# Strassen's seven products for the square output projections and the down projections

**Profiler page.** How to read it: one execution, slowest core, us unless ns; L and a number is a source line. 1 busy time by engine, 2 the same in 40 slices (tenths; PEclk the granted TensorE clock), 3 DMA queues, 4 the chain that set the end, 5 groups by cost and what they waited for, 6 DMA issues and landing times. The chain is left out here.

```text
span 3714.9 us, 66257 instructions
## 1 busy us (share of the span) xinstructions
PE 3390.4 (91%) x27064; PEld 2167.6 (58%) x27064; DVE 1286.1 (35%) x2824; ACT 896.6 (24%) x1671; POOL 486.9 (13%) x598
## 2 busy tenths in 40 slices
PE   6999999999998998999989679988988899999984
PEld 2557545555555575787445379975573456565543
DVE  1214143343001443344038744433242433333324
ACT  2123032222002242222021423334222122222211
POOL 0000022221000001333010000000000133333320
PEclk9999999999999999999999689999998999999997
DMA  5330124311111102542211000001112599999996
GB/s 217 121 109 30 42 105 166 147 57 54 47 48 56 46 7 102 210 165 88 78 67 52 0 3 4 4 23 51 46 42 68 211 353 355 357 365 351 355 388 227
DMA packets 98205, 484.34 MB, mean 130 GB/s; under 512 B 16978, under 2 KB 21106, under 8 KB 54592
## 3 DMA queue, kind: packets, MB, share of 16 engines
q1 hardware_dynamic: 81456, 442.88, 32.2%
q0 software_dynamic: 16528, 38.25, 3.1%
HBM read 466.11 MB, written 31.46 MB: 134 GB/s over the span
## 5 line engine op out<-in xcount | busy, mean ns | idle before, releaser
L918 PE MATMUL psum<-arena 128*128 128x384 f32 (+1 forms) x2464 | 678.5, 436 | 15.5 <-ACT arena L515 10.0
L918 PEld LDWEIGHTS psum<-arena 128*128 128x128 f32 x2464 | 466.9, 190 | 232.1 <-issue 35.8
L629 PE MATMUL psum<-arena 128*128 128x512 f32 x1088 | 514.5, 599 | 28.3 <-PEq L899 15.2
L3426 PE MATMUL psum<-arena 128*64 128x256 f32 x3072 | 352.6, 378 | 15.3 <-DMA arena<-exp_w_in 14.4
L3426 PEld LDWEIGHTS psum<-arena 128*64 128x64 f32 x3072 | 231.9, 134 | 160.9 <-issue 53.9
L629 PEld LDWEIGHTS psum<-arena 128*128 128x128 f32 x1088 | 207.8, 191 | 191.7 <-issue 178.2
L1037 DVE SCALAR_TENSOR_TENSOR arena<-arena 128x511 f32<-128x511 f32 (+1 forms) x264 | 177.0, 713 | 138.1 <-ACT arena L1015 135.0
L874 DVE SCALAR_TENSOR_TENSOR arena<-psum,arena 128x512 f32<-128x512 f32 (+1 forms) x56 | 36.3, 672 | 538.3 <-PE psum L631 291.7
L439 POOL TENSOR_TENSOR arena<-arena 128x512 f32<-128x512 f32 x44 | 55.9, 1270 | 1225.7 <-POOLq L605 1004.8
L989 ACT ACTIVATE arena<-psum 128x384 f32<-128x384 f32 (+1 forms) x176 | 76.7, 436 | 522.2 <-PE psum L918 521.9
L3440 PE MATMUL psum<-arena 128*64 128x512 f32 x768 | 185.3, 601 | 1.1 <-DMA arena<-exp_w_in 1.1
(11 more groups left out here) (514 smaller groups left out, 4975.9 us busy)
## 6 DMA issues: line engine op xcount, KB each, us to landing
arena<-exp_w_in SPq DMA_DIRECT2D x207, 1024.0 KB, 10.7
arena<-w_mod_r_in SPq DMA_DIRECT2D x72, 1024.0 KB, 7.9
arena<-w_ffn_up_in SPq DMA_DIRECT2D x44, 1024.0 KB, 4.8
arena<-w_ffn_down_in SPq DMA_DIRECT2D x16, 1408.0 KB, 6.1
arena<-w_in_in SPq DMA_DIRECT2D x35, 512.0 KB, 3.5
arena<-yrows SPq DMA_DIRECT2D x8, 2048.0 KB, 16.4
arena<-w_even_in_in SPq DMA_DIRECT2D x17, 512.0 KB, 3.5
arena<-w_qkv_in SPq DMA_DIRECT2D x12, 512.0 KB, 3.5
```

The source lines that it names most:

```text
L629: mm = pe.matmul(ps[:, 2 * b, :], lhsT, src[:, k, 0:LAT], start=(k == 0), stop=(k == kt - 1))
L918: return pe.matmul(pair_bank(ps, q, x, h), feed.weights(m, q, x)[:, k, :], b.moving(x)[:, k, :], start=(k == 0 and x in (1, 2, 7)), stop=( ...
L3426: mm = pe.matmul(ps[64 * c:64 * c + 64, 0, 0:256], xt[u][:, k, :], wgu[w][:, k, :, c * P:(c + 1) * P], start=(k == 0), stop=(k == KD - 1))
```

**Timings so far.**

| what | value |
| --- | --- |
| time, median of 3 runs | 3718.96 us (3718.44 to 3719.78) |
| profiled execution: time, span | 3716.73 us, 3714.9 us |
| TensorE matmul busy | 3390.4 us, 91% of the span |
| VectorE, ScalarE, GpSimd busy | 1286.1, 896.6, 486.9 us |
| mean granted TensorE clock | 0.957 of full speed |
| matmuls of `project` over 512 columns (L629) | 1088, 514.5 us busy |
| matmuls of `project` over 256 columns (L631) | 480, 143.9 us busy |

**Reference program.**

```python
# first_block, even layer (768 tokens), then odd layer (512 tokens)
x = x + g1 * (concatenate([fourier, gla]) @ w_even_out)    # 1024 x 1024
x = x + g2 * ((silu(g) * v) @ w_ffn_down[0])               # 2816 x 1024
x = x + g1 * (attention @ w_att_out)                       # 1024 x 1024
x = x + g2 * ((silu(g) * v) @ w_ffn_down[1])               # 2816 x 1024
# second_block (512 tokens)
x = x + g1 * (concatenate([y_rw_lat, y_hg_lat], axis=-1) @ w_out)   # 1024 x 1024
```

**Modification.** The five stages call `join` in place of `project`. The square projections use `Pairs`, with the weights of two output tiles in one transfer of 1 MB and two such pairs resident; the down projections use the new `DownPairs`, which keeps a pair in four pieces of 704 KB, each in one of eight places of the arena, with the place of every piece and sum laid out per pair. For the first down projection one place lies over two tables of constants (`rw_masks`, `rst64`), which are read again from DRAM at the end of that stage, and the next stage waits for them. The weights are laid out in pairs ahead of the launch, as those of the up projections are.

```diff
--- before.py
+++ after.py
@@ -123,33 +123,46 @@
         big = m["at"](BIG, 20, T)
         H = m["at"](BIG, KF, T)
+        free = BIG + 20000
+        parts = (free + 2 * T, free + 2 * T + T // 2, (free + 3 * T, free + 3 * T + P))
+        def halves(n):
+            return Halves(m, m["A"], KD // 2, n, NRM_RT, NRM_XN, free)
         evi = Feed(nc, "evi", io["w_even_in"], KD, 3)
         first_modulations(nc, m, io, evi)
         tables = {n: nc.alloc_semaphore("fft_" + n) for n in ("dft", "tab")}
         even_in(nc, m, io, evi, Norm(m, T, 0, (0, 0)), tables, Mods(m, io, [1, 2], [OFF["W"] + 3 * KD * P], [6, 7]))
         fourier(nc, m, tables)
-        evo = Feed(nc, "evo", io["w_even_out"], KD)
+        evo = Pairs(nc, "evo", io["w_even_out"])
         gla_scan(nc, m, evo)
         gla_out(nc, m)
         up = Pairs(nc, "up0", io["w_ffn_up"][0])
-        project(nc, m, "evo", evo, m["A"], [T] * KD, residual(m, T, 0, 2), squares=T, then=up)
-        down = Feed(nc, "dn0", io["w_ffn_down"][0], KF)
+        join(nc, m, "evo", evo, halves(T), T, 0, 2, parts, then=up)
+        A, W, over, unit = OFF["A"], OFF["W"], BIG + KF * T, KF * P // 2
+        down = DownPairs(nc, "dn0", io["w_ffn_down"][0], (W, W + unit, W + 2 * unit, W + 3 * unit, OFF["rw_masks"], A + 3 * unit,
+                                                          NRM_XN, NRM_XN + unit))
+        copies = (OFF["rows"], A + 4 * unit, (A + 4 * unit + T // 2, over + 6 * unit))
         spare = [BIG + (KF + 4) * T + u * MOD_PASS for u in range(2)]
         ffn_up(nc, m, 0, T, up, Norm(m, T, 1, (0, 3)), down, Mods(m, io, [3, 4, 5], spare, [6, 7]))
         qkv = Feed(nc, "qkv", io["w_qkv"], KD)
-        project(nc, m, "dn0", down, H, [T] * KD, residual(m, T, 0, 5), squares=T, then=qkv)
-        qkv_in(nc, m, io, qkv, Norm(m, T, 2, (1, 0)))
-        ato = Feed(nc, "ato", io["w_att_out"], KD)
+        b = Halves(m, H, KF // 2, T, over, over + 3 * unit, A)
+        tables = {"rwt": nc.alloc_semaphore("rw_tables")}
+        join(nc, m, "dn0", down, b, T, 0, 5, copies, then=qkv, also=lambda sp, s: reload_tables(sp, m, io, down, s, tables))
+        qkv_in(nc, m, io, qkv, Norm(m, T, 2, (1, 0)), tables)
+        ato = Pairs(nc, "ato", io["w_att_out"])
         attention(nc, m, io, ato)
         up = Pairs(nc, "up1", io["w_ffn_up"][1])
-        project(nc, m, "ato", ato, m["A"], [LAT] * KD, residual(m, LAT, 1, 2), squares=LAT, then=up)
-        down = Feed(nc, "dn1", io["w_ffn_down"][1], KF)
+        join(nc, m, "ato", ato, halves(LAT), LAT, 1, 2, parts, then=up)
+        down = DownPairs(nc, "dn1", io["w_ffn_down"][1], (W + unit, W + 2 * unit, W + 3 * unit, A, W, A + unit, A + 2 * unit,
+                                                          A + 3 * unit))
         ffn_up(nc, m, 1, LAT, up, Norm(m, LAT, 3, (1, 3)), down, Mods(m, io, [6, 7, 8], spare, [6, 7]))
         rwp = Feed(nc, "rwp", io["w_in_2"][0:15], KD)
         ctx = {"ctx": nc.alloc_semaphore("ctx2")}
-        project(nc, m, "dn1", down, H, [LAT] * KD, residual(m, LAT, 1, 5), squares=LAT, then=rwp,
-                also=lambda sp: load_ctx(sp, m, io, ctx), gain=COL["gfin"], ctx=ctx)
+        b = Halves(m, H, KF // 2, LAT, over, over + 2 * unit, over + 4 * unit)
+        join(nc, m, "dn1", down, b, LAT, 1, 5, (OFF["rows"], A + 4 * unit, (over + 6 * unit,)), then=rwp,
+             also=lambda sp, s: load_ctx(sp, m, io, ctx), gain=COL["gfin"], ctx=ctx)
         gates, masks = {"gw": nc.alloc_semaphore("rw_gw")}, {"mk": nc.alloc_semaphore("rw_mk")}
         rwkv_in(nc, m, rwp, TwoNorms(m, 4, (2, 0), COL["gfin"]), lambda sp: load_rwkv_gates(sp, m, io, {**gates, **masks}))
@@ -159,11 +172,10 @@
         rwkv_out(nc, m, io, hgp)
         hgrn_in(nc, m, hgp, Norm(m, T, 4, (2, 0), kept=True))
         hgrn_scan(nc, m)
-        out = Feed(nc, "out", io["w_out_2"], KD)
+        out = Pairs(nc, "out", io["w_out_2"])
         hgrn_out(nc, m, io, out)
         early = {n: nc.alloc_semaphore("rou_" + n) for n in ("w", "wsg", "wsd")}
-        project(nc, m, "out", out, m["A"], [LAT] * KD, residual(m, LAT, 2, 2), squares=LAT,
-                also=lambda sp: router_tables(sp, m, io, early))
+        join(nc, m, "out", out, halves(LAT), LAT, 2, 2, parts, also=lambda sp, s: router_tables(sp, m, io, early))
         norm_only(nc, m, "n7", Norm(m, LAT, 5, (2, 3)))
         router(nc, m, io, early)
         experts(nc, m, io)
@@ -446,6 +458,69 @@
         pool.wait_ge(s["mm"], self.made[p, 2])
         pool.wait_ge(s["ws"], 4 * p + 2)
         pool.tensor_tensor(a12, a12, self.piece(m, p, 5), SUB).then_inc(s["ws"], 1)
+class DownPairs(Pairs):
+    KH = KF // 2
+    PLACES = ((4, 0, 1, 2, 5, 6), (3, 7, 4, 6, 1, 5), (2, 0, 3, 5, 4, 1), (6, 7, 2, 1, 3, 4))
+    def __init__(self, nc, name, w, places):
+        self.w, self.n, self.unit, self.places = w, w.shape[0], self.KH * P, places
+        self.sems = {f"w{u}": nc.alloc_semaphore(f"{name}_w{u}") for u in range(8)}
+        self.order = [(p, x) for p in range(self.n) for x in (1, 2, 6, 7, 5, 4, 3)]
+        self.made = {job: j + 1 for j, job in enumerate(self.order)}
+    def piece(self, m, p, j):
+        return m["at"](self.places[self.PLACES[p][j]], self.KH, P)
+    def load(self, m, e, p, j):
+        u = self.PLACES[p][j]
+        e.dma_start(m["at"](self.places[u], self.unit), self.w[p][:, j * self.unit:(j + 1) * self.unit]
+                    ).then_inc(self.sems[f"w{u}"], 16)
+    def arrived(self, e, p, j):
+        u = self.PLACES[p][j]
+        e.wait_ge(self.sems[f"w{u}"], 16 * sum(u in at[0:4] for at in self.PLACES[0:p + 1]))
+    def behind(self, m, e, feed, mm):
+        for j in range(4):
+            lo = self.places[self.PLACES[0][j]] - OFF["W"]
+            if 0 <= lo < 2 * KF * P:
+                e.wait_ge(mm, feed.last_over(lo, lo + self.unit))
+            self.load(m, e, 0, j)
+    def rest(self, m, e, s):
+        for p in range(1, self.n):
+            for j, back, x in ((0, 2, 4), (1, 2, 3), (2, 1, 1), (3, 1, 6)):
+                if p >= back:
+                    e.wait_ge(s["mm"], self.made[p - back, x])
+                if back == 1:
+                    e.wait_ge(s["ws"], 4 * p - 3 + j)
+                self.load(m, e, p, j)
+    def last_over(self, lo, hi):
+        n = self.n
+        ends = {self.PLACES[p][j]: self.made[p, x] for p in range(n)
+                for j, x in ((0, 1), (1, 3), (2, 7), (3, 4), (4, 5), (5, 6))}
+        return max(count for u, count in ends.items()
+                   if 0 <= self.places[u] - OFF["W"] < min(hi, 2 * KF * P) and self.places[u] - OFF["W"] + self.unit > lo)
+    def sums(self, pool, m, s, p):
+        a11, a21, a22, s1, s2 = (self.piece(m, p, j) for j in (0, 2, 3, 4, 5))
+        for j in (0, 2, 3):
+            self.arrived(pool, p, j)
+        if p:
+            pool.wait_ge(s["mm"], self.made[p - 1, 7])
+        pool.tensor_tensor(s1, a21, a22, ADD).then_inc(s["ws"], 1)
+        if p:
+            pool.wait_ge(s["mm"], self.made[p - 1, 5])
+        pool.wait_ge(s["ws"], 4 * p + 1)
+        pool.tensor_tensor(s2, s1, a11, SUB).then_inc(s["ws"], 1)
+        pool.tensor_tensor(a21, a11, a21, SUB).then_inc(s["ws"], 1)
 class Halves:
@@ -1113,6 +1188,14 @@
             for k in range(KD):
                 dve.scalar_tensor_tensor(X[:, k, 0:LAT], X[:, k, 0:LAT], m["cols"][:, gain + k:gain + k + 1], root,
                                          MUL, MUL).then_inc(s["x"], 1)
+def reload_tables(sp, m, io, feed, s, tables):
+    sp.wait_ge(s["mm"], feed.made[feed.n - 1, 6])
+    sp.wait_ge(s["ws"], 4 * feed.n)
+    for name in ("rw_masks", "rst64"):
+        sp.dma_start(m[name], io[name]).then_inc(tables["rwt"], 16)
 def load_ctx(sp, m, io, sems):
@@ -1612,11 +1695,11 @@
             ("vt", 1), ("q", 4), ("q", 5), ("q", 6), ("q", 7)]
-def qkv_in(nc, m, io, feed, norm):
-    st, s = stage(nc, "qkv", Norm.SEMS + "tab mm sq sm krt kr rope fin wide kn vc vt vo qrt own", feed.sems)
+def qkv_in(nc, m, io, feed, norm, tables):
+    st, s = stage(nc, "qkv", Norm.SEMS + "tab mm sq sm krt kr rope fin wide kn vc vt vo qrt own", {**feed.sems, **tables})
     ps, at, cols = m["ps"], m["at"], m["cols"]
     dst = at(BIG, 12, T)
     cos, sin = at(QK_COS, LAT), at(QK_SIN, LAT)
@@ -1641,6 +1724,7 @@
             sp.dma_start(cos, io["rope_cos"]).then_inc(s["tab"], 16)
             sp.dma_start(sin, io["rope_sin"]).then_inc(s["tab"], 16)
             feed.rest(m, sp, s["mm"])
+            sp.wait_ge(s["rwt"], 32)
         @block.tensor
         def _(pe):
@@ -3651,13 +3735,13 @@
         "w_even_in": tiles(np.concatenate([w[:, 2048:2064], np.zeros((D, P - 16), w.dtype), w[:, 512:1536], w[:, 0:512],
                                            w[:, 1536:2048]], axis=1)),
-        "w_gla_gate": x["w_gla_gate"][0], "w_even_out": tiles(x["w_even_out"][0]),
-        "w_qkv": np.roll(tiles(x["w_qkv"][0]), 4, axis=0), "w_att_out": tiles(x["w_att_out"][0]),
```

(6 more changed lines are left out.)

**Outcome.** The kernel now needs 1.8% less time.

The changed kernel takes 3649.6 us (3648.2 to 3650.7) against 3718.7 us before (3717.7 to 3719.8): ratio 0.9819, 95% interval 0.9807 to 0.9830, 69 us less. The profiled execution has a span of 3646.4 us.

The account below looks back on a forecast made before the run. TensorE's matmul streaming was taken to bound the five changed projections; an eighth less of about 571 us saves 71.4 us, less 2 to 3 us allowed for losses, giving 3650 us, range 3645 to 3663.

Parts of the forecast that it names:

- The pace: Five changed projections: half-width matmuls stream at the old cost, 1.68 ns a column, as the up projections' 384-column products do.
- The sum: Five changed stages: streaming falls by an eighth, 28.4 + 18.9 + 10.3 + 6.9 + 6.9 = 71.4 us, all on the path.
- the first pair's sums in the down stages: Two GpSimd weight sums, about 9.2 us, against 9.4 or 14.2 us of two sum-free products; VectorE's first two sums 9.6 us.
- the slow start: Slower streaming after the stage boundary, one of the losses within the 2 to 3 us allowed.
- The small allowances: Single copies in the 512-column square stages, one of the losses within the 2 to 3 us allowed.
- The allowance of 2 to 3 us: Loss allowed for first-pair waits, slower streaming after the stage boundary and single copies in the 512-column square stages.
- The slower end: Loads, sums and products over shared places serialise, over 9 us in each of eight down pairs, near 3725 us; slower 0.02.

**Why the prediction was right in its sum, and which term was mis-sized.**

**The main cause.** The kernel is 69 us faster because TensorE streams seven products, each over half of k and half of the columns, where it streamed the equal of eight, in five stages that TensorE bounds. With an eighth product put back, whose result nobody reads, and all else of the change kept, the kernel took 3718.4 us, ratio 0.9998 to the kernel before: the gain is gone to within its interval.

**The pace.** The prediction took the tile periods of the down projections, 1.68 ns a column, and assumed the same for narrower matmuls, since the up projections showed 18.08 us for 28 products of 384 columns. It holds: a down pair takes 49.75 us over 768 columns (49.79 by that rate). Over 512 columns it took 33.32 us instead of 33.07, so there the narrower matmul costs 0.8% more per column, 1.0 us over the four pairs.

**The sum.** 71.4 us of streaming were forecast, 2 to 3 us of loss allowed, 3650 us named. The five stages shrank by 68.1 us, the time is 3649.6 us. With only the square projections changed the kernel took 3696.0 us, so these bring 23.1 us (24.1 forecast) and the down projections, by what is left, 46 (47.3 forecast).

**The step that was mis-sized: the first pair's sums in the down stages.** The prediction counted GpSimd's two weight sums (9.2 us, as an upper estimate) and VectorE's first two source sums (9.6 us, at 4224 elements) side by side, as if neither engine slowed the other. In the first pair both engines have work at once and take turns. The weight sums took 14.9 us in the first down stage (7.50 and 7.37 us, where one takes 3.16 alone) and 11.7 us in the second; VectorE's two took 12.0 and 9.1 us. When VectorE was made to wait until two weight sums were done, these took 3.15 and 3.17 us. So 9.2 us was no upper bound, and the sums did not fit behind the 9.4 us of the second down's first two products.

The Trainium skill, "SBUF — State Buffer", section "SBUF: two separate sides", states that of a VectorE instruction with two SBUF inputs and a GpSimd instruction that reads SBUF the one that starts first gets the shared port pair for its whole length, and the other fully blocks. The trace agrees: a 5.93 us VectorE sum ends 2.95 us after the GpSimd sum that was running at its start, against 3.09 us alone.

**Why that cost so little.** In the second down stage TensorE waited 0.45 us for the second weight sum and 0.94 us for the third, 1.4 us in all; in the first it did not wait at all. The cover was longer than forecast too: behind the idle time of the stage boundary (6.3 us for the second down) TensorE's first two products took 11.68 us instead of 9.45, with a mean granted clock of 0.83 over them (1.00 behind them), a mix of its levels of 1.2 and 2.4 GHz. The kernel before starts its second down at nearly the same clock (0.85 over the first 10.8 us), so the slow start, which the prediction counted among the losses, took little from the gain and hid part of the wait. Of the second down's 3.0 us of shortfall the traces give 1.4 us to these waits, 1.0 us to pace and, by estimate, 0.4 us to the start (2.2 us lost over the first two products, where the streaming of the whole stage lost 1.8 us before); the rest stays open.

**The small allowances.** Single waits of TensorE for a copy of ScalarE were forecast for the 512-column square stages: there is one in each, 0.67 us, and one of 0.76 us in the 768-column stage, which was not forecast.

**Where the total was luck.** The allowance of 2 to 3 us was too small. Without the idle ends of the stages, in which TensorE waits for the next stage to begin, the five stages gave 65.8 us of the 71.4, a loss of 5.6 us: 3.5 us of waits (1.4 for sums, 2.1 for copies), 1.0 us of pace in the second down, and some 1 us of slower starts and pace in all, not taken apart further. The stage ends, which the prediction did not count, became 2.3 us shorter (21.6 to 19.3 us over the five) and hid part of that loss. 1.0 us of this lies in the even out stage (4.74 to 3.70 us); no run shows what shortened it. So the agreement with 3650 us to 0.4 us is in part luck, and finer than the 2.5 us by which executions of the changed kernel differ.

**The slower end did not come.** Loads, sums and products over shared places were feared to serialise every down pair, by over 9 us each. From the second pair on GpSimd's sums take about 3.2 us each, it waits for TensorE between them (11.15 and 22.1 us idle within a pair of 49.75), and TensorE's timeline has no gap in the first down stage.

**What to carry to other kernels.**

When TensorE's period per tile is pure streaming, price a scheme that saves multiplications by columns streamed, take the cost per column from a stage that already has that shape, and check that the added sums fit behind products that need none of them. Put the first pair's sums in order by what one engine alone takes, and add them up where GpSimd and VectorE both read their operands from SBUF: in these runs such sums did not overlap. Repeating the removed work, with nothing else changed, is a cheap way to show what a gain came from.

**What the runs showed of the hardware that was not expected.**

GpSimd and VectorE sums on SBUF operands alternated by whole instructions: 3.15 and 3.09 us alone, 5.8 to 6.0 us each when both had work. A short VectorE instruction can be held long: with VectorE held back, a scalar_tensor_tensor over 384 elements, which takes 0.62 us when GpSimd is idle, was recorded with 8.90 us, and ended 0.4 us after the 4224-element GpSimd sum that ran meanwhile:

```profile
926.45 8.90 DVE L887 SCALAR_TENSOR_TENSOR arena<-arena 128x384 f32<-128x384 f32 x1
```

The hold was already in a row that the prediction used, GpSimd's 5.01 us for 1536 elements in the kernel before. It began 0.05 us after this VectorE sum:

```profile
481.49 1.76 DVE L483 TENSOR_TENSOR arena<-arena 128x1536 f32<-128x1536 f32 x1
```

Without the time until that sum's end it is 3.3 us, or 2.1 ns an element, near the 2.2 ns of the sums that ran alone (3.16 us for 1408). In the changed kernel GpSimd's sum of the same size, begun when no VectorE sum ran, took 3.44 us:

```profile
380.26 3.44 POOL L562 TENSOR_TENSOR arena<-arena 128x1536 f32<-128x1536 f32 x1
```

A duration taken as the engine's rate was in part a wait for another engine.
